# Expert routers of a two-layer decoder: the first expert group starts behind one gathered part, and the gate row is awaited where it is used

## The chip, the cores and the metric

The kernel runs on one core of a Trainium2 chip. The metric is the device time of one execution in microseconds (us). Before the change the median of three runs is 1657.12 us (1656.44 to 1658.31).

## The reference, cut to what matters

The program is a small model on 256 tokens of width 1024: two layers of a first block (an attention and convolution mixer, then a short convolution mixer, each followed by a mixture of experts), and one layer of a second block. The part around the change is the mixture of experts, which comes once in each of the two layers:

```python
def ec_moe(h, w_r, w_gate, w_up, w_down):
    cap = max(1, EC_CAPACITY * n // N_EXPERTS)            # 32 tokens for each of 16 experts
    aff = softmax(einsum("bnd,de->bne", h, w_r), axis=-1)
    gates, idx = lax.top_k(swapaxes(aff, 1, 2), cap)      # each expert picks its 32 tokens
    xs = h[bidx, idx]
    hid = silu(einsum("becd,edf->becf", xs, w_gate)) * einsum("becd,edf->becf", xs, w_up)
    ys = einsum("becf,efd->becd", hid, w_down) * gates[..., None]
    return zeros_like(h).at[bidx, idx].add(ys)
```

Each expert has three weight matrices of 1024 x 1024 float32 numbers. Both layers together read 403 MB of expert weights.

## The kernel before, in words

**Weights.** All weights of the program run through a ring of nine slots in SBUF, 2 MB each. SyncE issues one transfer for each 2 MB chunk, in the fixed order in which TensorE uses them (line 484). A transfer waits until the chunk nine places earlier is used up: TensorE's last product with a chunk counts the semaphore `chunks_used` up, and SyncE waits for that count. Nothing else paces the stream. Expert weights come in four groups of four experts, 24 chunks to a group: eight for the gate matrices, eight for up, eight for down.

**The router**, `route(l)` for layer l, is a chain between TensorE and VectorE. TensorE computes the affinities and transposes them into a PSUM bank, 16 experts by 256 tokens. VectorE copies the bank to SBUF (`affT`, line 1513), then four times takes the eight largest numbers of each row and strikes them out (lines 1516 and 1517), counts ranks (lines 1519 to 1521), and hands the ranks to TensorE, which transposes them (line 2226). VectorE copies the transposed ranks (`rankT`, line 1526) and compares them with a row of slot numbers (`lists`, line 1530): for each expert a matrix of zeros and ones that says which token stands in which of its 32 slots. It makes the lists of the first group of four experts (two instructions of 128 columns), then those of the other twelve experts (two of 384 columns). Before the copy of `rankT` VectorE also waits for `gate_in`, the arrival of the layer's gate row in `gate_bc`, which a GpSimd transfer brings and which line 1571 multiplies with.

**An expert group**, `experts(l, g)`. TensorE gathers the group's tokens by products with the lists, in four parts of two column blocks each (`gather(b)`, line 2280, full 128 x 128 products). Each part lands in a bank of its own and is scaled and shifted into `xsT`, parts 0 and 2 by VectorE (line 1550), parts 1 and 3 by ScalarE (line 770). Then come the gate matrices. The first four chunks hold two experts' rows each and are taken one at a time (`pair_chunk(..., b, pair)`, line 2251); the four experts of a group occupy 32 columns of TensorE's array each, so the chunk of pair 0 fills the first 64 columns of the array and that of pair 1 the other 64. The other four gate chunks hold one expert each and are taken in twos (`single_step`, line 2272); up and down follow in the same way. In the code before, part b + 1 is gathered ahead of the wait for part b, in every group.

GpSimd's `rank_rows` (line 1057) starts when the first group's lists are there; its result is used after the gate products.

Of the kernel before, what the change touches and what calls it, by code (L numbers as in the profile page):

```python
# [9 lines left out]
ALU = mybir.AluOpType  # L10
AX = mybir.AxisListType

P = 128
D = 1024
N = 256
NT = N // P
# [9 lines left out]
E, CAP, F = 16, 32, 1024  # L26
EG = 4
# [9 lines left out]
C_ID, C_FOX, C_COS, C_SIN, C_T, C_IOTA, C_SCAN, C_E4, C_GRP = 0, 128, 256, 320, 384, 385, 417, 673, 801  # L37
# [83 lines left out]
def build(nc, a):  # L121
    ctx = ExitStack()
    with ctx:
# [12 lines left out]
        def sem(name):  # L136
            if name not in sems:
                sems[name] = ctx.enter_context(nc.semaphore(name))
            return sems[name]
# [6 lines left out]
        cst = sb("cst", [P, C_W])  # L146
# [13 lines left out]
        sm = sb("small", [P, 256])  # L160
        scr = sb("scratch", [P, 10496])
        ps = ctx.enter_context(nc.psum_tensor("ps", [P, 8, 512], F32))
# [53 lines left out]
        onehot = at(6656, t=NT, s=E * CAP)  # L216
        affT = at(7680, n=N)
# [968 lines left out]
        def _(dve):  # L1186
# [293 lines left out]
            dve.wait_ge(sem("gate_in"), 16)  # L1480
            add_gated(0, "ev_out", (0, 1, 4, 5), ev_temp)

            def route(l):
                name = f"moe{l}"
                u = NORMS.index(name)

                def normed_tile(t):

                    dve.wait_ge(sem("norm_rstd"), 2 * u + t + 1)
                    nc.vector.tensor_scalar(rows[:, t, :], h[:, t, :], rstd[:, u, t:t + 1], None, ALU.mult)\  # L1490
                        .then_inc(sem("norm_rows"), 1)

                dve.wait_ge(sem("h_ready"), 4 * (l + 1))
                transposed(name, xT)
                normed_tile(0)

                dve.wait_ge(sem("mo_logits"), 2 * l + 1)
                nc.vector.tensor_copy(parts, ps[:, 0, 0:N]).then_inc(sem("mo_operand"), 1)
                dve.wait_ge(sem("mo_logits"), 2 * l + 2)
                dve.wait_ge(sem("norm_rstd"), 2 * u + 2)  # L1500
                for t in range(NT):
                    link.mark(nc.vector.scalar_tensor_tensor(aff[:, t, :], ps[:, 1, E * t:E * (t + 1)], rstd[:, u, t:t + 1],
                                                             router_bias, ALU.mult, ALU.add))
                link.wait()
                nc.vector.tensor_reduce(sm[:, 130:132], aff, AX.X, ALU.max, negate=True).then_inc(sem("mo_max"), 1)
                normed_tile(1)
                dve.wait_ge(sem("mo_exp"), 2 * l + 2)
                link(nc.vector.reciprocal(sm[:, 134:136], sm[:, 132:134]))
                nc.vector.tensor_tensor(aff, aff, sm[:, 134:136].unsqueeze(2).broadcast_to([P, NT, E]), ALU.mult)\
                    .then_inc(sem("mo_operand"), 1)  # L1510

                dve.wait_ge(sem("mo_affT_ps"), l + 1)
                link(nc.vector.tensor_copy(affT[0:E, :], ps[0:E, 0, 0:N]))
                for i in range(CAP // 8):
                    left = work if i else affT
                    link(nc.vector.max(sm[0:E, 144:152], left[0:E, :]))
                    link(nc.vector.match_replace(work[0:E, :], sm[0:E, 144:152], left[0:E, :], -1.0))

                link(nc.vector.tensor_scalar(smaskE[0:E, :], work[0:E, :], 0.0, None, ALU.is_lt))
                link(nc.vector.tensor_tensor_scan(rank[0:E, :], smaskE[0:E, :], smaskE[0:E, :], 0.0, ALU.add, ALU.max))  # L1520
                nc.vector.tensor_tensor(rank[0:E, :], rank[0:E, :], smaskE[0:E, :], ALU.mult).then_inc(sem("mo_operand"), 1)
                dve.wait_ge(sem("mo_operand"), 3 * l + 3)

                dve.wait_ge(sem("mo_rankT_ps"), l + 1)
                dve.wait_ge(sem("gate_in"), 32 * (l + 1))
                link(nc.vector.tensor_copy(flat(rankT), ps[:, 2, 0:NT * E]))
                def lists(t, e0, e1):

                    iota = cst[:, C_IOTA:C_IOTA + CAP].unsqueeze(1).broadcast_to([P, e1 - e0, CAP])
                    return nc.vector.tensor_tensor(onehot[:, t, CAP * e0:CAP * e1].rearrange("p (e c) -> p e c", c=CAP), iota,  # L1530
                                                   rankT[:, t, e0:e1].unsqueeze(2).broadcast_to([P, e1 - e0, CAP]), ALU.is_equal)

                for t in range(NT):
                    last = lists(t, 0, EG)
                    if l == t == 0:
                        last.then_inc(sem("mo_h"), 1)
                last.then_inc(sem("mo_lists"), 1)
                for t in range(NT):
                    last = lists(t, EG, E)
                last.then_inc(sem("mo_lists"), 1)  # L1540

            def experts(l, g):
                base = GROUP_CHUNKS[l][g]
                scale, shift = affine(f"moe{l}")
                n = g + GROUPS * l

                for b in (0, 2):
                    dve.wait_ge(sem("mo_gather"), 4 * n + (b + 1))
                    for k in (2 * b, 2 * b + 1):
                        last = nc.vector.tensor_scalar(xsT[:, k, :], ps[:, GATHER[b], P * (k % 2):P * (k % 2 + 1)],  # L1550
                                                       scale[:, k:k + 1], shift[:, k:k + 1], ALU.mult, ALU.add)
                    last.then_inc(sem("mo_xsT_dve"), 1)

                dve.wait_ge(sem("mo_affbc"), n + 1)
                dve.wait_ge(sem("mo_comb"), 4 * n + 1)
                nc.vector.scalar_tensor_tensor(sel_w, ps[:, 4, 0:N], cst[:, C_T:C_T + 1], aff_bc, ALU.is_equal, ALU.mult)\  # L1556
                    .then_inc(sem("mo_sel"), 1)
                dve.wait_ge(sem("mo_silu"), n + 1)
                used_up(dve, base + 2 * KD - 1)
                nc.vector.tensor_tensor(hid, hid, ps[:, 2:4, :].rearrange("p b f -> p (b f)"), ALU.mult)\  # L1560
                    .then_inc(sem("mo_hid"), 1)
                dve.wait_ge(sem("mo_hT_ps"), 2 * n + 2)
                if l == 0 and g > 1:
                    dve.wait_ge(sem("mem_out"), 16)
                nc.vector.tensor_copy(flat(hT[:, 0:4, :]), pb(6)).then_inc(sem("mo_hT_dve"), 1)
                for j in range(2):
                    if j:
                        used_up(dve, base + 3 * KD - 1)
                    else:
                        dve.wait_ge(sem("mo_y_half"), n + 1)  # L1570
                    nc.vector.tensor_tensor(ym[:, 512 * j:512 * j + 512], pb(4 + j), gate_bc[:, 512 * j:512 * j + 512],  # L1571
                                            ALU.mult).then_inc(sem("mo_ym"), 1)
                dve.wait_ge(sem("mo_h"), 4 * n + 1)
                for i in range(4):
                    dve.wait_ge(sem("mo_comb"), 4 * n + i + 2)
                    t, s = i // 2, slice(512 * (i % 2), 512 * (i % 2) + 512)
                    nc.vector.tensor_tensor(h[:, t, s], h[:, t, s], pb((6, 7, 4, 5)[i]), ALU.add).then_inc(sem("mo_h"), 1)
                dve.wait_ge(sem("mo_h"), 4 * (GROUPS * l + g + 1) + 1)
# [330 lines left out]
        def _(pe):  # L1909
# [323 lines left out]
            def experts(l, g):  # L2233
# [42 lines left out]
                def gather(b):  # L2276

                    for k in (2 * b, 2 * b + 1):
                        for t in range(NT):
                            last = mm(ps[:, GATHER[b], P * (k % 2):P * (k % 2 + 1)], run_slice(rows[:, t, :], k),  # L2280
                                      onehot[:, t, P * g:P * (g + 1)], start=(t == 0), stop=(t == NT - 1))
                    last.then_inc(sem("mo_gather"), 1)


                pe.wait_ge(sem("mo_h"), 4 * n + 1)
                gather(0)
                for b in range(4):
                    if b < 3:
                        gather(b + 1)
                    if b % 2:  # L2290
                        pe.wait_ge(sem("mo_xsT_act"), 2 * n + (b // 2 + 1))
                    else:
                        pe.wait_ge(sem("mo_xsT_dve"), 2 * n + (b // 2 + 1))
                    if b < 2:
                        for pair in range(2):
                            pair_chunk(0, (0, 1), xsT, 0, b, pair)
                single_step(0, (0, 1), xsT, 1)

                pe.wait_ge(sem("mo_lists"), 3 * l + 3)
# [428 lines left out]
```

## Time and profile before

| what | value |
|---|---|
| median of 3 runs | 1657.12 us |
| profiled execution, its own time | 1658.83 us |
| span of the profiled execution | 1657.0 us |
| TensorE busy | 1459.3 us, 88% of the span |
| VectorE busy | 486.3 us, 29% |
| bytes read from memory | 558.74 MB |
| mean granted clock of TensorE | 0.964 of full speed |

The span runs from the first instruction to the last; the execution's own time is 1.8 us longer, for what lies around it. Busy shares are means over stages that differ: some are paced by the weight stream, some by TensorE. All times below are counted from the start of the span. The first router's chain lies at 200 to 217 us, the second one's at 798 to 813 us.

### The profile page before, as it was taken

What the parts mean: (1) busy time and instruction counts of PE and PEld (TensorE: products, weight loads), DVE (VectorE), ACT (ScalarE), POOL (GpSimd) and SP (SyncE); (2) the same over time, 40 slices, a digit from 0 to 9 for tenths busy, and PEclk for the clock granted to TensorE, in tenths of its full rate; (3) what the DMA queues carried; (4) which work ended last, traced back from release to release, by engine and by line L of the source; (5) the groups of instructions that cost most, each with busy time, mean ns of one, the idle gap of its engine ahead of it and who ended that gap; (6) DMA issues with size and microseconds to landing.
All of it is one profiled execution on the core that took longest, in us unless ns stands there. A gap on an engine that the chain in (4) does not pass through costs nothing. (4 is left out here: it accounts for less than half of the span.)

```text
span 1657.0 us, 17609 instructions
## 1 busy us (share of the span) xinstructions
PE 1459.3 (88%) x7700; PEld 815.8 (49%) x7700; DVE 486.3 (29%) x746; ACT 338.6 (20%) x514; POOL 118.8 (7%) x113
## 2 busy tenths in 40 slices
PE   4999879888798899799798878888888999999999
PEld 2754632232242342299533323323225767788897
DVE  1787620100100000256501001001004754345443
ACT  1122500110000000233200000000003745554442
POOL 0000010000000000100100000000003044430000
PEclk8999989999989999999899999999999999999999
DMA  9989989999999999994599999999999844244410
GB/s 375 409 327 417 421 346 426 419 428 425 419 428 425 413 430 426 403 402 180 187 429 421 428 428 421 428 426 423 427 425 348 289 152 153 102 152 176 182 51 26
DMA packets 93298, 563.06 MB, mean 340 GB/s; under 512 B 8048, under 2 KB 9448, under 8 KB 53670
## 3 DMA queue, kind: packets, MB, share of 16 engines
q1 hardware_dynamic: 89504, 551.77, 81.7%
q0 software_dynamic: 2384, 9.42, 1.5%
q8 instruction: 61, 1.00, 0.2%
q10 hardware_dynamic: 1334, 0.75, 0.2%
q14 instruction: 15, 0.12, 0.0%
HBM read 558.74 MB, written 3.17 MB: 339 GB/s over the span
## 5 line engine op out<-in xcount | busy, mean ns | idle before, releaser
L2272 PE MATMUL ps<-ring,scratch 128*32 128x512 f32 x2048 | 436.9, 611 | 54.9 <-DMA ring<-in_moe_w_up 27.1
L2272 PEld LDWEIGHTS ps<-ring,scratch 128*32 128x32 f32 x2048 | 129.0, 112 | 349.7 <-issue 342.6
L2251 PE MATMUL ps<-ring,scratch 128*32 128x512 f32 x1024 | 207.7, 607 | 29.8 <-DMA ring<-in_moe_w_down 29.8
L1983 PE MATMUL ps<-ring_parts,scratch_parts 128*128 128x512 f32 x640 | 180.4, 403 | 5.0 <-DVE xT_parts L1228 1.4
L1983 PE MATMUL ps<-scratch_parts,ring_parts 128*128 128x256 f32 x704 | 146.4, 283 | 0.0
L1983 PEld LDWEIGHTS ps<-ring_parts,scratch_parts 128*128 128x128 f32 x640 | 119.4, 189 | 32.5 <-DVE xT_parts L1228 1.6
L2251 PEld LDWEIGHTS ps<-ring,scratch 128*32 128x32 f32 x1024 | 50.6, 111 | 162.6 <-issue 109.8
L625 ACT ACTIVATE ring_parts<-ring 128x2048 fp32r<-128x2048 f32 x56 | 106.4, 1919 | 93.1 <-PE ps L1983 86.6
L474 DVE TENSOR_TENSOR ring_parts<-ring,ring_parts 128x2048 fp32r<-128x2048 f32 x46 | 105.6, 2296 | 54.9 <-ACT ring_parts L625 53.9
L1983 PEld LDWEIGHTS ps<-scratch_parts,ring_parts 128*128 128x128 f32 x704 | 115.0, 189 | 0.3
L1571 DVE TENSOR_TENSOR scratch<-ps,gate_bc 128x512 f32<-128x512 f32 x16 | 11.1, 691 | 252.2 <-PE ps L2251 252.2
L1983 PE MATMUL ps<-xT_parts,ring_parts 128*128 128x256 f32 x288 | 80.5, 280 | 1.3 <-DVE xT_parts L1219 1.3
L2280 PE MATMUL ps<-scratch,rows 128*128 128x128 f32 x256 | 66.7, 422 | 14.8 <-DVE scratch L1600 5.6
L1560 DVE TENSOR_TENSOR scratch<-scratch,ps 128x1024 f32<-128x1024 f32 x8 | 9.8, 1221 | 233.1 <-PE ps L2272 233.1
L2280 PEld LDWEIGHTS ps<-scratch,rows 128*128 128x128 f32 x256 | 61.5, 327 | 33.0 <-issue 17.2
L1968 PE MATMUL ps<-ring,xT 128*128 128x512 f32 x160 | 69.5, 593 | 2.2 <-DVE xT L1207 2.2
L770 ACT ACTIVATE scratch<-ps,mod_cols,scale_cols 128x128 f32<-128x128 f32 x32 | 12.9, 454 | 281.9 <-PE ps L2280 281.9
L1983 PE MATMUL ps<-ring_parts,xT_parts 128*128 128x512 f32 x176 | 69.0, 392 | 0.0
L1556 DVE SCALAR_TENSOR_TENSOR scratch<-ps,cst,scratch 128x256 f32<-128x256 f32 x8 | 3.9, 484 | 188.2 <-ACT scratch L774 188.2
L1983 PEld LDWEIGHTS ps<-xT_parts,ring_parts 128*128 128x128 f32 x288 | 54.6, 190 | 1.8 <-issue 1.5
L782 ACT ACTIVATE scratch<-ps 128x512 f32<-128x512 f32 x8 | 4.8, 597 | 247.4 <-PE ps L2306 247.4
L1924 PE MATMUL ps<-ring,silu_c 128*32 128x512 f32 x384 | 47.5, 637 | 7.8 <-issue 6.9
(397 smaller groups left out, 1542.4 us busy)
## 6 DMA issues: line engine op xcount, KB each, us to landing
ring<-in_moe_w_gate SPq DMA_DIRECT2D x64, 2048.0 KB, 31.2
ring<-in_moe_w_up SPq DMA_DIRECT2D x64, 2048.0 KB, 19.2
ring<-in_moe_w_down SPq DMA_DIRECT2D x64, 2048.0 KB, 30.3
ring<-in_ada_w SPq DMA_DIRECT2D x24, 2048.0 KB, 20.9
ring<-in_mlp_w SPq DMA_DIRECT2D x16, 2048.0 KB, 8.9
ring<-in_sc_w_in SPq DMA_DIRECT2D x6, 2048.0 KB, 21.4
ring<-in_w_in SPq DMA_DIRECT2D x6, 2048.0 KB, 20.2
ring<-in_xattn_wkv SPq DMA_DIRECT2D x4, 2048.0 KB, 35.6
```

The source lines that it names most:

```text
L474: ops.tensor_tensor(lo, w, hi.bitcast(F32), ALU.subtract).then_inc(sem("w_split"), 1)
L625: nc.scalar.activation(hi, w, ACT.Copy).then_inc(sem("w_high"), 1)
L770: last = nc.scalar.activation(xsT[:, k, :], ps[:, GATHER[b], P * (k % 2):P * (k % 2 + 1)], ACT.Identity, scale=scale[:, k:k + 1], bias=shi ...
L782: nc.scalar.activation(flat(hT[:, 4:8, :]), pb(7), ACT.Copy).then_inc(sem("mo_hT_act"), 1)
L1560: nc.vector.tensor_tensor(hid, hid, ps[:, 2:4, :].rearrange("p b f -> p (b f)"), ALU.mult)\
L1571: nc.vector.tensor_tensor(ym[:, 512 * j:512 * j + 512], pb(4 + j), gate_bc[:, 512 * j:512 * j + 512], ALU.mult).then_inc(sem("mo_ym"), 1)
L1924: last = mm(ps[32 * j:32 * j + 32, bank, :], lhs, rhs, start=(c == k == 0), stop=(c == 3 and k == 1))
L1968: last = mm(ps[:, banks[t], col:col + width], lhs[:, k, P * t:P * (t + 1)], slot8(i)[:, k, 0:width], start=(k == 0), stop=(k == KD - 1))
L1983: last = mm(out, lhs[x], rhs[y], start=start and n == 0, stop=stop and n == 2)
L2251: last = mm(ps[32 * j:32 * j + 32, banks[half], :], src[:, k, CAP * j:CAP * (j + 1)], w[:, e, col:col + 512], start=(k == 0), stop=(k == K ...
L2272: last = mm(ps[32 * j:32 * j + 32, banks[half], :], src[:, k, CAP * j:CAP * (j + 1)], w[e][:, 0, col:col + 512], start=(k == 0), stop=(k = ...
L2280: last = mm(ps[:, GATHER[b], P * (k % 2):P * (k % 2 + 1)], run_slice(rows[:, t, :], k), onehot[:, t, P * g:P * (g + 1)], start=(t == 0), s ...
```

## The change

There are four edits.

1. The largest eight numbers are first taken from the PSUM bank itself; the copy to `affT` comes later, behind the ranks.
2. The wait for the gate row moves from the copy of the ranks to its use, the product with `gate_bc`.
3. VectorE makes the lists of the other twelve experts behind the scaling of part 0 of the first group.
4. In a layer's first group TensorE does not gather part b + 1 ahead of the wait for part b. It waits for part b, runs the chunk of pair 0, gathers part b + 1, and runs the chunk of pair 1. The other groups keep their order.

```diff
@@ route(l), VectorE
                 dve.wait_ge(sem("mo_affT_ps"), l + 1)
-                link(nc.vector.tensor_copy(affT[0:E, :], ps[0:E, 0, 0:N]))
                 for i in range(CAP // 8):
-                    left = work if i else affT
-                    link(nc.vector.max(sm[0:E, 144:152], left[0:E, :]))
-                    link(nc.vector.match_replace(work[0:E, :], sm[0:E, 144:152], left[0:E, :], -1.0))
+                    left = work[0:E, :] if i else ps[0:E, 0, 0:N]
+                    link(nc.vector.max(sm[0:E, 144:152], left))
+                    link(nc.vector.match_replace(work[0:E, :], sm[0:E, 144:152], left, -1.0))
...
                 nc.vector.tensor_tensor(rank[0:E, :], rank[0:E, :], smaskE[0:E, :], ALU.mult).then_inc(sem("mo_operand"), 1)
+                nc.vector.tensor_copy(affT[0:E, :], ps[0:E, 0, 0:N])
                 dve.wait_ge(sem("mo_operand"), 3 * l + 3)
 
                 dve.wait_ge(sem("mo_rankT_ps"), l + 1)
-                dve.wait_ge(sem("gate_in"), 32 * (l + 1))
                 link(nc.vector.tensor_copy(flat(rankT), ps[:, 2, 0:NT * E]))
...
                 for t in range(NT):
                     last = lists(t, 0, EG)
                     if l == t == 0:
                         last.then_inc(sem("mo_h"), 1)
-                last.then_inc(sem("mo_lists"), 1)
-                for t in range(NT):
-                    last = lists(t, EG, E)
                 last.then_inc(sem("mo_lists"), 1)
@@ experts(l, g), VectorE, behind the scaling of part b
                     last.then_inc(sem("mo_xsT_dve"), 1)
+                    if g == b == 0:
+                        for t in range(NT):
+                            last = lists(t, EG, E)
+                        last.then_inc(sem("mo_lists"), 1)
...
                     else:
+                        dve.wait_ge(sem("gate_in"), 32 * (l + 1))
                         dve.wait_ge(sem("mo_y_half"), n + 1)
@@ experts(l, g), TensorE
+                def gathered(b):
+
                     if b % 2:
                         pe.wait_ge(sem("mo_xsT_act"), 2 * n + (b // 2 + 1))
                     else:
                         pe.wait_ge(sem("mo_xsT_dve"), 2 * n + (b // 2 + 1))
-                    if b < 2:
-                        for pair in range(2):
+
+                gather(0)
+                for b in range(4):
+                    if g and b < 3:
+                        gather(b + 1)
+                    gathered(b)
+                    for pair in range(2):
+                        if b < 2:
                             pair_chunk(0, (0, 1), xsT, 0, b, pair)
+                        if g == pair == 0 and b < 3:
+                            gather(b + 1)
                 single_step(0, (0, 1), xsT, 1)
```

On TensorE, this is the first group of the first layer before, from the transposes of the ranks on (`MATMUL ps<-scratch,rows` is a gather, four products to a part; `ps<-ring,scratch` are products with weights, eight to a pair chunk):

```order
L2226 MATMUL ps<-cst,scratch 128x16 x2
L2280 MATMUL ps<-scratch,rows 128x128 x8
L2251 MATMUL ps<-ring,scratch 32x512 x16
L2280 MATMUL ps<-scratch,rows 128x128 x4
L2251 MATMUL ps<-ring,scratch 32x512 x16
L2280 MATMUL ps<-scratch,rows 128x128 x4
L2272 MATMUL ps<-ring,scratch 32x512 x32
```

And this is the same place of the change, whose line numbers here are one higher:

```order
L2227 MATMUL ps<-cst,scratch 128x16 x2
L2281 MATMUL ps<-scratch,rows 128x128 x4
L2252 MATMUL ps<-ring,scratch 32x512 x8
L2281 MATMUL ps<-scratch,rows 128x128 x4
L2252 MATMUL ps<-ring,scratch 32x512 x16
L2281 MATMUL ps<-scratch,rows 128x128 x4
L2252 MATMUL ps<-ring,scratch 32x512 x8
L2281 MATMUL ps<-scratch,rows 128x128 x4
L2273 MATMUL ps<-ring,scratch 32x512 x32
```

The first pair chunk stands behind one gathered part instead of two; the second and third pair chunks stand side by side, and the first and the fourth each stand alone between two gathers.

On VectorE, this is the end of the router and the start of the first group before (`scratch<-cst,scratch` are the lists, `scratch<-ps,scale_cols,mod_cols` the scaling of a part, two instructions to a part):

```order
L1519 TENSOR_SCALAR scratch<-scratch 16x256
L1520 SCALAR_TENSOR_TENSOR scratch<-scratch 16x256
L1521 TENSOR_TENSOR scratch<-scratch 16x256
L1526 COPY scratch<-ps 128x32
L1530 TENSOR_TENSOR scratch<-cst,scratch 128x128 x2
L1530 TENSOR_TENSOR scratch<-cst,scratch 128x384 x2
L1550 TENSOR_SCALAR scratch<-ps,scale_cols,mod_cols 128x128 x4
```

And of the change:

```order
L1524 TENSOR_SCALAR scratch<-scratch 16x256
L1525 SCALAR_TENSOR_TENSOR scratch<-scratch 16x256
L1526 TENSOR_TENSOR scratch<-scratch 16x256
L1527 COPY scratch<-ps 16x256
L1531 COPY scratch<-ps 128x32
L1486 TENSOR_TENSOR scratch<-cst,scratch 128x128 x2
L1546 TENSOR_SCALAR scratch<-ps,scale_cols,mod_cols 128x128 x2
L1486 TENSOR_TENSOR scratch<-cst,scratch 128x384 x2
L1546 TENSOR_SCALAR scratch<-ps,scale_cols,mod_cols 128x128 x2
```

The wide copy from the bank now stands behind the ranks, and the two wide lists stand between the scaling of part 0 and that of part 2.

## Rows read from the trace of the kernel before

**Rows 1.** The page's 40 slices: mean busy share of the DMA engines, and their rate.

```profile
DMA  9989989999999999994599999999999844244410
GB/s 375 409 327 417 421 346 426 419 428 425 419 428 425 413 430 426 403 402 180 187 429 421 428 428 421 428 426 423 427 425 348 289 152 153 102 152 176 182 51 26
```

**Rows 2.** Stretches: length, busy of five engines, PEclk, DMA share, GB/s.

```profile
221.90:226.90 5.00, 5.00 (x30) 1.41 (x28) 0.00 (x0) 0.10 (x1) 0.00 (x0) 0.85 0.12 23
247.50:745.00 497.50, 433.45 (x2105) 185.22 (x2102) 66.42 (x98) 47.52 (x77) 12.46 (x19) 0.97 1.01 420
809.00:818.00 9.00, 5.20 (x22) 4.38 (x24) 6.62 (x15) 0.70 (x2) 4.76 (x3) 0.54 0.00 0
822.00:1250.00 428.00, 364.59 (x1654) 126.44 (x1651) 27.07 (x44) 14.62 (x27) 0.00 (x0) 0.95 1.01 425
```

**Rows 3.** Timeline of SyncE's queue: issue time, and for merged issues their stretch.

```profile
225.88 2.08 SPq L484 DMA_DIRECT2D ring<-in_moe_w_up  x2
227.63 0.33 SPq L484 DMA_DIRECT2D ring<-in_moe_w_up  x1
245.06 0.81 SPq L484 DMA_DIRECT2D ring<-in_moe_w_up  x2
820.90 2.08 SPq L484 DMA_DIRECT2D ring<-in_moe_w_up  x2
840.08 0.80 SPq L484 DMA_DIRECT2D ring<-in_moe_w_up  x2
```

**Rows 4.** Timeline, first router: start, length, engine, line, idle before and its releaser.

```profile
208.21 0.41 DVE L1513 COPY scratch<-ps 16x256 f32<-16x256 f32 x1 [0.69 <-PE ps L2220]
216.26 0.19 DVE L1526 COPY scratch<-ps 128x32 f32<-128x32 f32 x1 [2.32 <-DMA gate_bc<-gate_scratch]
216.48 3.13 DVE L1530 TENSOR_TENSOR scratch<-cst,scratch 128x128 f32<-128x128 f32 x4
217.07 4.08 PE L2280 MATMUL ps<-scratch,rows 128*128 128x128 f32 x16 [2.69 <-DVE scratch L1530]
219.53 0.72 DVE L1550 TENSOR_SCALAR scratch<-ps,scale_cols,mod_cols 128x128 f32<-128x128 f32 x2
221.08 6.51 PE L2251 MATMUL ps<-ring,scratch 128*32 128x512 f32 x32
```

**Rows 5.** Timeline, second router and first gate products.

```profile
812.37 0.19 DVE L1526 COPY scratch<-ps 128x32 f32<-128x32 f32 x1 [0.54 <-PE ps L2226]
813.19 4.07 PE L2280 MATMUL ps<-scratch,rows 128*128 128x128 f32 x16 [0.91 <-issue]
817.19 5.42 PE L2251 MATMUL ps<-ring,scratch 128*32 128x512 f32 x32
822.54 2.13 PE L2280 MATMUL ps<-scratch,rows 128*128 128x128 f32 x8
824.60 5.38 PE L2251 MATMUL ps<-ring,scratch 128*32 128x512 f32 x32
832.09 0.81 ACT L770 ACTIVATE scratch<-ps,mod_cols,scale_cols 128x128 f32<-128x128 f32 x2 [13.98 <-PE ps L2280]
832.99 7.53 PE L2272 MATMUL ps<-ring,scratch 128*32 128x512 f32 x42 [0.94 <-issue]
```

**Rows 6.** Stretches of 1 us in which the granted clock rises.

```profile
223.00:224.00 1.00, 1.00 (x9) 0.17 (x8) 0.00 (x0) 0.00 (x0) 0.00 (x0) 0.81 0.00 0
817.00:818.00 1.00, 1.00 (x6) 0.29 (x6) 0.00 (x0) 0.70 (x2) 1.00 (x2) 0.85 0.00 0
```

**Rows 7.** Stretches: one chunk's transfer alone, and the stream behind its restart.

```profile
774.90:782.00 7.10, 5.83 (x25) 4.81 (x26) 5.77 (x6) 3.07 (x3) 0.00 (x0) 1.00 0.80 295
229.00:247.50 18.50, 17.55 (x97) 6.96 (x98) 0.73 (x2) 0.81 (x2) 0.00 (x0) 1.00 1.01 430
```

**Rows 8.** Groups by line, shapes apart: the same reduction from PSUM and from SBUF.

```profile
L1858 DVE TENSOR_REDUCE small<-ps 128x1 f32<-128x256 f32 x8 | 3.4, 425 | 12.3 <-PE ps L2594 12.3
L1836 DVE TENSOR_REDUCE small<-scratch 128x1 f32<-128x256 f32 x8 | 3.4, 420 | 0.3
```

More of the change, by code:

```diff
@@ L1481, in _, with lists @@
             add_gated(0, "ev_out", (0, 1, 4, 5), ev_temp)
+            def lists(t, e0, e1):
+                iota = cst[:, C_IOTA:C_IOTA + CAP].unsqueeze(1).broadcast_to([P, e1 - e0, CAP])
+                return nc.vector.tensor_tensor(onehot[:, t, CAP * e0:CAP * e1].rearrange("p (e c) -> p e c", c=CAP), iota,
+                                               rankT[:, t, e0:e1].unsqueeze(2).broadcast_to([P, e1 - e0, CAP]), ALU.is_equal)
             def route(l):
@@ L1521, in route @@
                 nc.vector.tensor_tensor(rank[0:E, :], rank[0:E, :], smaskE[0:E, :], ALU.mult).then_inc(sem("mo_operand"), 1)
+                nc.vector.tensor_copy(affT[0:E, :], ps[0:E, 0, 0:N])
                 dve.wait_ge(sem("mo_operand"), 3 * l + 3)
                 dve.wait_ge(sem("mo_rankT_ps"), l + 1)
-                dve.wait_ge(sem("gate_in"), 32 * (l + 1))
                 link(nc.vector.tensor_copy(flat(rankT), ps[:, 2, 0:NT * E]))
[L1527 to L1531, printed above, removed]
                 for t in range(NT):
@@ L2285, in experts @@
                 pe.wait_ge(sem("mo_h"), 4 * n + 1)
[L2286 to L2289, printed above, removed]
+                def gathered(b):
                     if b % 2:
```

## The prediction

> **What bounds the kernel now.** I read the 40 slices first. The DMA engines are full in nearly all slices of the two expert layers, and the reader is to see the two dips, in the sixth slice and around the nineteenth: they lie at the two routers [rows 1]. The stretches say it more sharply: from 247.5 to 745 us and from 822 to 1250 us the DMA share is 1.01, without a gap, at 420 and 425 GB/s, while just ahead of each of them the engines stand nearly still, 0.12 in the 5 us from 221.9 and 0.00 in the 9 us from 809 [rows 2]. So each expert layer is a stream of 2 MB chunks, and TensorE ends soon after the last one lands. The time of a layer is set by when the stream, once the ring is full and it has stopped, runs without a break again. The PE rows of the page tell nothing here.
>
> What starts it again stands in SyncE's issues [rows 3]. Behind the first router the chunks released by the first group go out at 225.88, 227.63 and, as fifth and sixth, at 245.06; behind the second the first goes out at 820.90 and the fifth at 840.08. First to fifth is 19.2 us in both layers.
>
> How long the stream lives on four chunks is worked out from [rows 7]. A chunk alone took 7.1 us from its issue to its last byte (295 GB/s times 7.1 us is the 2.1 MB); in the stream, at 430 GB/s, one takes 4.88 us. A restart therefore costs 2.2 us beside the bytes, and four chunks last 7.1 + 3 x 4.88 = 21.7 us from the first issue. Before, the fifth issue came 2.5 us ahead of that and nothing broke. That margin is the number to watch.
>
> **The change, part by part.**
>
> *The copy to `affT`.* It takes 0.41 us on the router's chain [rows 4] and moves behind the ranks, where VectorE was idle for 0.54 us until TensorE had transposed them [rows 5]; 0.41 fits in 0.54. If the cover were gone it would cost what it saved. Saved: 0.41 us per router. The first maximum and the first replacement now read PSUM. The same reduction of 256 numbers took 425 ns from PSUM and 420 from SBUF [rows 8], so I take nothing; both ends are within 0.05 us. The Trainium skill (VectorE: DVE Perf Modes, on the TRN2 errata) gives a fixed 120 cycles for a source in PSUM against 58 in SBUF. By that the two instructions would cost an estimated 0.13 us per router more and the sum would be 0.26 us higher; the rows, with 5 ns, decide against it.
>
> *The gate row.* In the first router VectorE sat idle for 2.32 us before the copy of `rankT`, and the DMA of the gate row ended it [rows 4]; in the second one the same copy waited 0.54 us, for TensorE [rows 5]. Saved: 1.78 us in the first router, nothing in the second. At its new place, in front of the product with `gate_bc` at the end of the group, the row has long landed.
>
> So the first lists come 2.19 us earlier in layer 0 and 0.41 us earlier in layer 1: 2.60 us.
>
> *The first gathered part.* The first weight product stood 4.0 us behind the first gather, with two parts between (217.07 to 221.08 [rows 4]); one part takes 2.06 us (822.54 to 824.60 [rows 5]). Then TensorE must now wait for the scaling of that part. VectorE's two instructions took 0.72 us [rows 4]; with the handing over on both sides I take 0.85 us, a little less than the 0.94 us that TensorE waited for ScalarE's 0.81 us [rows 5]. The first weight product starts 2.9 us behind the first gather instead of 4.0. Saved: 1.1 us per router, 2.2 us in both. The wide lists are no longer in front of the scaling; VectorE has nothing else until part 2, so they are hidden, also if they again take the better part of the 3.13 us of all lists [rows 4].
>
> *What it does to the fifth chunk.* Here lies the cost. Two pair chunks in a row took 5.35 us to the next gather (817.19 to 822.54 [rows 5]), although their releases are 1.75 us apart [rows 3]: the second runs in the other half of the array beside the first. A pair chunk alone is thus 5.35 - 1.75 = 3.6 us. Before, all four stood in twos; now one stands alone, two together, one alone. From the first weight product to the fifth chunk's release it was 840.08 - 817.19 = 22.9 us. Now: 3.6, gather 2.06, 5.35, gather 2.06, 3.6, then the last gather with its scaling, 3.1 us (822.54 to 832.99 is 10.45, less 2.06 and 5.3), then 7.1 us (832.99 to 840.08): 26.9 us. The first chunk's release stays 3.7 us behind its start, as at 820.90. First to fifth becomes 23.1 us.
>
> A side rule bears on this. The Trainium skill (TensorEngine Tiling (Array Packing), Key Properties) says that changing the tiling mode, not just the tile, drains TensorE. By it each of the two added switches between full-array gathers and 32-column products is paid in full and the sum is as I make it; if products could run on across the switch, the lone chunks would hand over 1.75 us earlier each, and the sum would be some 7 us lower. The trace agrees with the rule: the gather at 822.54 starts only as the pair ends [rows 5].
>
> 23.1 us is more than 21.7. The stream runs dry 1.4 us before the fifth issue and then pays a second restart, 2.2 us. Added: 3.6 us per router, 7.2 us. The lower end is the dry time alone, 1.4 us per router, if the restart hides; nothing in the rows shows one that hides.
>
> *The clock.* While TensorE waits in the router its granted clock falls to 1.2 GHz, half. Before, it rose again inside the first pair chunk: at 223.38 in layer 0 (0.81 of the slice, so 0.38 us of it at half) and at 817.3 in layer 1 [rows 6]. That is 6.3 and 4.1 us after the first gather; the first chunk ran for 2.3 and 0.1 us at half speed and lost half of that, 1.2 us in all. Now the chunk starts 1.1 us earlier against the gather, and there is a new pause of 0.85 us between. If the pause does not matter the rise comes 4.1 to 6.3 us after the gather, 1.2 to 3.4 us into the chunk; if it begins anew, 4.1 to 6.3 us into it. Half of that is lost: 0.6 to 3.2 us per router. I take the middle, 1.9, since no row has such a pause: 3.8 against 1.2, so +2.6 us (0.0 to +5.2).
>
> **The sum.** -2.6 - 2.2 + 7.2 + 2.6 = +5.0 us. The profiled execution took 1658.83 us (its span 1657.0 and 1.8 around it), so it would take 1663.8. It lies 1.7 us above the median, so the median to forecast is 1657.1 + 5.0 = **1662.1 us**. With the ends of the unknown terms: -4.8 + 2.8 + 0.0 = -2.0 and -4.8 + 7.2 + 5.2 = +7.6, thus 1655.1 to 1664.7. Behind the fifth chunk the releases keep their old spacing and are early for the stream, so the delay stays as it is to the layer's end, and moves all that follows.
>
> **The rivals.**
>
> *The first release alone decides* (the other side). Then the stream starts as early as the first chunk allows: -4.8 us, and with a clock that costs no more than before 1652.3 us. For it speaks that the DMA stood still until exactly that release. Against it speaks the margin: it holds only if the fifth issue comes within 21.7 us of the first, 1.4 us less than I reckon. Chance 0.12.
>
> *The same, but the clock takes it back.* No stall at the fifth chunk, and 1.9 us per router of slower first chunk: -4.8 + 2.6 = -2.2, 1654.9 us; the upper end of the clock gives +0.4. Chance 0.15.
>
> *The two middle chunks do not overlap*, because a wait for ScalarE's part stands between them now. Then another 1.75 us per router: 1665.6 us. ScalarE's 0.81 us fits into the 1.75 us before the second of them would start, which speaks against it. Chance 0.07.
>
> *The change doesn't do what it says*: behind the gate row another wait ends just as late, or the copy doesn't fit behind the ranks. Then up to 2.6 us of gain are missing: 1664.7 us. In layer 1 the same chain ran without that wait, which speaks against it. Chance 0.05.
>
> **How the numbers follow.** The forecast has a chance of 0.61. 0.2% is 3.3 us, about what a measurement of this kernel can tell from no change. Of the forecast's 0.61 the part with little clock loss and a partly hidden restart lies below +3.3, so 0.50 slower and 0.11 same. The middle chunks and the missing gain add 0.12 slower; the first release alone gives 0.10 faster and 0.02 same; with the clock 0.03 faster and 0.12 same. Together 0.13 faster, 0.25 same, 0.62 slower. The range is 1655.5 to 1664.8 us: it takes in the bounds of the clock and of the second restart and the rival in which the clock takes the gain back, and leaves out the full gain and the cases above. The likeliest case alone has 1659 to 1664.7.
>
> **What would show it.** Router: no DMA wait before the copy of `rankT` in layer 0, the first gather near 214.9 us. The first pair chunk 2.9 us behind the first gather, its release 3.7 us later plus half of the time at half clock. Then a fifth issue some 23 us behind the first, and just before it a hole in the DMA share that the kernel before does not have; the same in layer 1. I am wrong if there is no such hole, or if the clock is back before the first chunk. I am right in the place but wrong in the size if the hole is there and the clock rises sooner or later than the middle.

## The result, and the profile after

The changed kernel is slower: 1666.82 us median of 6 runs (1661.81 to 1669.20), beside 1657.03 us (1656.44 to 1658.31, 6 runs) for the kernel before on the same chip. The ratio is 1.0057, 95% interval 1.0046 to 1.0068. The forecast was +5.0 us and a range that ended at 1664.8 us; the loss is +9.8 us. The profiled execution took 1667.11 us, its span 1665.3 us, beside 1658.83 and 1657.0 before: 8.3 us. That profile's first router began 1.45 us earlier, for reasons that lie ahead of the change (last section), so 9.75 us of difference lie behind that point.

Three views of the profile after answer to the groups of before. The first is the timeline: start, length, engine, line, then the idle time ahead and what ended it. It answers to [rows 4, 5].

```profile
206.76 0.42 DVE L1521 MAX8 small<-ps 16x8 f32<-16x256 f32 x1 [0.69 <-PE ps L2221]
...
211.98 0.41 DVE L1527 COPY scratch<-ps 16x256 f32<-16x256 f32 x1
212.60 0.19 DVE L1531 COPY scratch<-ps 128x32 f32<-128x32 f32 x1 [0.22 <-PE ps L2227]
212.83 0.49 DVE L1486 TENSOR_TENSOR scratch<-cst,scratch 128x128 f32<-128x128 f32 x2
213.42 2.21 PE L2281 MATMUL ps<-scratch,rows 128*128 128x128 f32 x8 [0.93 <-DVE scratch L1486]
215.67 0.73 DVE L1546 TENSOR_SCALAR scratch<-ps,scale_cols,mod_cols 128x128 f32<-128x128 f32 x2 [2.35 <-PE ps L2281]
216.31 1.79 DVE L1486 TENSOR_TENSOR scratch<-cst,scratch 128x384 f32<-128x384 f32 x2
216.45 6.51 PE L2252 MATMUL ps<-ring,scratch 128*32 128x512 f32 x16 [0.82 <-DVE scratch L1546]
222.90 2.13 PE L2281 MATMUL ps<-scratch,rows 128*128 128x128 f32 x8
224.96 5.38 PE L2252 MATMUL ps<-ring,scratch 128*32 128x512 f32 x32
230.27 2.13 PE L2281 MATMUL ps<-scratch,rows 128*128 128x128 f32 x8
232.33 3.63 PE L2252 MATMUL ps<-ring,scratch 128*32 128x512 f32 x16
235.89 2.13 PE L2281 MATMUL ps<-scratch,rows 128*128 128x128 f32 x8
238.92 13.52 PE L2273 MATMUL ps<-ring,scratch 128*32 128x512 f32 x62 [0.90 <-ACT scratch L770]
...
814.96 2.21 PE L2281 MATMUL ps<-scratch,rows 128*128 128x128 f32 x8 [0.93 <-issue]
817.99 6.12 PE L2252 MATMUL ps<-ring,scratch 128*32 128x512 f32 x16 [0.82 <-DVE scratch L1546]
```

The four edits do what they say. The DMA wait of 2.32 us ahead of the copy of `rankT` is gone; the copy at 211.98 lies where VectorE had been idle; the wide lists run for 1.79 us while TensorE is in the first chunk. From the router's first row to the first gather it is now 6.66 us (206.76 to 213.42) instead of 8.86 [rows 4]. The cost is in the rows at 216.45 and 232.33: a chunk that stands alone took 3.63 us at full clock, and the first one 6.51 us.

SyncE's issues answer to [rows 3].

```profile
223.01 0.33 SPq L484 DMA_DIRECT2D ring<-in_moe_w_up  x1
228.63 0.33 SPq L484 DMA_DIRECT2D ring<-in_moe_w_up  x1
...
247.72 0.80 SPq L484 DMA_DIRECT2D ring<-in_moe_w_up  x2
...
824.15 0.33 SPq L484 DMA_DIRECT2D ring<-in_moe_w_up  x1
829.77 0.33 SPq L484 DMA_DIRECT2D ring<-in_moe_w_up  x1
...
848.86 0.80 SPq L484 DMA_DIRECT2D ring<-in_moe_w_up  x2
```

From the first issue to the fifth it is 24.71 us in both layers (223.01 to 247.72, 824.15 to 848.86), where it was 19.2. The second issue too comes later behind the first, 5.62 us instead of 1.75, since the first two chunks no longer run side by side and a gather stands between them. The stretches say what this does to the stream and what the clock did (columns as in [rows 2]).

```profile
222.00:223.00 1.00, 1.00 (x5) 0.11 (x1) 0.00 (x0) 0.00 (x0) 0.00 (x0) 0.85 0.00 0
239.00:240.00 1.00, 1.00 (x4) 0.24 (x6) 0.00 (x0) 0.00 (x0) 0.00 (x0) 0.68 1.11 475
242.00:243.00 1.00, 1.00 (x6) 0.24 (x4) 0.00 (x0) 0.00 (x0) 0.00 (x0) 0.61 1.15 492
245.20:249.00 3.80, 3.80 (x28) 1.16 (x26) 0.00 (x0) 0.00 (x0) 0.00 (x0) 1.00 0.44 108
250.00:747.00 497.00, 433.89 (x2104) 186.86 (x2101) 66.32 (x98) 47.49 (x77) 12.45 (x19) 0.96 1.01 420
823.00:824.00 1.00, 1.00 (x6) 0.11 (x2) 0.00 (x0) 0.00 (x0) 0.00 (x0) 0.98 0.00 0
841.00:842.00 1.00, 1.00 (x6) 0.27 (x4) 0.00 (x0) 0.00 (x0) 0.00 (x0) 0.50 0.97 410
846.00:850.00 4.00, 4.00 (x30) 1.19 (x28) 0.00 (x0) 0.00 (x0) 0.00 (x0) 1.00 0.32 74
```

The hole is there in both layers, around the fifth issue: a DMA share of 0.44 in the 3.8 us from 245.2 and 0.32 in the 4 us from 846, where the kernel before has none [rows 2, 7]. Behind it the stream runs at 1.01 and 420 GB/s as before, so nothing is won back. The clock rises in 222 to 223, near the end of the first chunk (0.85: 0.3 us of that slice still at half, thus 8.9 us behind the first gather), and by the same reading at 823.04, 8.1 us behind it. Then comes something that was not expected: at 239.37 (0.68 of that slice) it falls to half once more, until 242.78 (0.61). The same happens in layer 1, from 840.1 on (0.50 in the stretch from 841). Each fall lasts 3.4 us.

### The profile page after: what moved, and what is told of

Same layout as the page of the kernel before. It is cut to its first block and busy times, and to the rows that moved or that the text cites. A ratio compares the mean times of both kernels' runs of the same rounds, so it can differ in the third digit from the quotient of the medians.

```text
span 1665.3 us, 17615 instructions
## 1 busy us (share of the span) xinstructions
PE 1467.4 (88%) x7700; PEld 819.1 (49%) x7700; DVE 484.5 (29%) x746; ACT 338.4 (20%) x514; POOL 117.7 (7%) x113
## 5 line engine op out<-in xcount | busy, mean ns | idle before, releaser
L2273 PE MATMUL ps<-ring,scratch 128*32 128x512 f32 x2048 | 439.8, 618 | 59.4 <-DMA ring<-in_moe_w_up 29.0
L2252 PE MATMUL ps<-ring,scratch 128*32 128x512 f32 x1024 | 212.0, 612 | 28.1 <-DMA ring<-in_moe_w_down 26.3
L1984 PE MATMUL ps<-ring_parts,rows_parts 128*128 128x512 f32 x160 | 52.6, 398 | 1.3 <-DVE ring_parts L474 1.0
```

Source lines behind the costliest of these rows:

```text
L1984: last = mm(out, lhs[x], rhs[y], start=start and n == 0, stop=stop and n == 2)
L2252: last = mm(ps[32 * j:32 * j + 32, banks[half], :], src[:, k, CAP * j:CAP * (j + 1)], w[:, e, col:col + 512], start=(k == 0), stop=(k == K ...
L2273: last = mm(ps[32 * j:32 * j + 32, banks[half], :], src[:, k, CAP * j:CAP * (j + 1)], w[e][:, 0, col:col + 512], start=(k == 0), stop=(k = ...
```

## The experiments

The kernel before had a median of 1656.04 us beside the first four kernels and of 1657.05 us beside the other four. In the diffs, "-" is the change and "+" the experiment. "Start" is the first weight product of a layer, "release" the first chunk issued behind the router.

**TensorE's order of before, with the other three edits.**

```diff
                 for b in range(4):
-                    if g and b < 3:
+                    if b < 3:
                         gather(b + 1)
                     gathered(b)
-                    for pair in range(2):
-                        if b < 2:
+                    if b < 2:
+                        for pair in range(2):
                             pair_chunk(0, (0, 1), xsT, 0, b, pair)
-                        if g == pair == 0 and b < 3:
-                            gather(b + 1)
```

> The change without its fourth edit: TensorE takes the gathers and the pair chunks of the first group in the order of the kernel before; the copy behind the ranks, the gate row at its use and the lists behind the scaling of part 0 stay. Theory (the new order costs everything: it makes the fifth chunk late and costs clock): the first gather comes 2.2 us earlier in layer 0 and 0.4 us in layer 1, the fifth issue is 19.2 us behind the first, no hole in the stream, about 2.6 us faster than before, 1654.4 us. Rival (the router's edits cost too, or their gain is taken by the next wait): within 1 us of before, or slower.

It took 1653.48 us, ratio 0.9987 (0.9978 to 0.9996): the only order tried that beats both kernels. First to fifth issue, in SyncE's rows of its trace, is 19.19 us in both layers, as before.

```profile
223.14 0.33 SPq L484 DMA_DIRECT2D ring<-in_moe_w_up  x1
...
242.32 0.81 SPq L484 DMA_DIRECT2D ring<-in_moe_w_up  x2
...
817.54 0.33 SPq L484 DMA_DIRECT2D ring<-in_moe_w_up  x1
...
836.73 0.33 SPq L484 DMA_DIRECT2D ring<-in_moe_w_up  x1
```

And in its stretches the stream has no gap from 226 us on:

```profile
226.00:745.00 519.00, 455.86 (x2225) 196.01 (x2226) 68.54 (x102) 50.69 (x82) 12.45 (x19) 0.96 1.01 420
```

So the router's edits do gain, 2.6 us by the medians (0.04 to 0.22% by the interval), and the whole loss comes with the order of TensorE.

**Both pauses filled.** Two products of 128 x 128 stand in front of the waits for part 0 and for part 3, so that TensorE does not stand still there.

```diff
+            def fill(count, width):
+                for _ in range(count):
+                    mm(ps[:, 5, 0:width], ident, cst[:, 0:width], start=True, stop=True)
...
+                    if g == 0 and b in (0, 3):
+                        fill(2, P)
                     gathered(b)
```

> The change with two 128 x 128 products in each of TensorE's two pauses of the first group (behind the gather of part 0 and behind that of part 3); nothing reads their results. Theory (the pauses hold the clock down and let it fall): the clock rises within 6.3 us of the first gather as before the change, and the short second fall at half clock, 3.4 us long in both layers of the change, goes; the fifth issue comes some 23 us behind the first instead of 24.7; 3 to 6 us faster than the change, about 1662 us. Rival (the lone pair chunks, which fill half of the array, are what the clock follows): no difference from the change, 1666 to 1667 us, or slower by the 0.2 us that the products run over the pause.

It took 1661.35 us, ratio 1.0036 (1.0024 to 1.0048), so by the two ratios it won back about 3.5 us of the change's loss, by products that compute nothing. The clock rose 5.3 and 4.6 us behind the first gather, and it did not fall a second time. The fifth issue:

```profile
222.69 0.33 SPq L484 DMA_DIRECT2D ring<-in_moe_w_up  x1
...
245.70 0.80 SPq L484 DMA_DIRECT2D ring<-in_moe_w_up  x2
...
820.34 0.33 SPq L484 DMA_DIRECT2D ring<-in_moe_w_up  x1
...
843.35 0.81 SPq L484 DMA_DIRECT2D ring<-in_moe_w_up  x2
```

That is 23.01 us in both layers, the 23.1 us of the prediction. With the clock up the order alone costs 23.01 + 2.2 - 21.7 = 3.5 us per layer; the rest of the 24.71 us was clock.

**The first group behind one part, but its pair chunks in twos.**

```diff
-                    if g and b < 3:
+                    if b < 3 and (g or b == 2):
                         gather(b + 1)
                     gathered(b)
-                    for pair in range(2):
-                        if b < 2:
+                    if b < 2:
+                        for pair in range(2):
                             pair_chunk(0, (0, 1), xsT, 0, b, pair)
-                        if g == pair == 0 and b < 3:
-                            gather(b + 1)
+                    if g == b == 0:
+                        gather(1)
+                        gather(2)
```

> The change with its pair chunks in twos again: gather 0, scaling, both pair chunks of step 0, gathers 1 and 2, both pair chunks of step 1, gather 3. The first chunk still starts behind one gathered part. Theory (lone pair chunks make the fifth chunk late): fifth issue 21.3 us behind the first instead of 24.7, no dry stream or one of under 1 us; of the change's loss of 9.8 us the 7.2 us of the late chunk go, as does most of the second fall of the clock; what stays is the first chunk's half clock behind the pause; 1655 to 1659 us. Rival (the pause ahead of the first chunk is the whole loss): 1664 us or more.

It took 1660.78 us, ratio 1.0030 (1.0018 to 1.0042): slower than the 1655 to 1659 us expected, though the fifth issue came where it was expected and ahead of the end of the four chunks.

```profile
223.63 0.33 SPq L484 DMA_DIRECT2D ring<-in_moe_w_up  x1
...
244.64 0.33 SPq L484 DMA_DIRECT2D ring<-in_moe_w_up  x1
...
821.56 0.33 SPq L484 DMA_DIRECT2D ring<-in_moe_w_up  x1
...
842.58 0.80 SPq L484 DMA_DIRECT2D ring<-in_moe_w_up  x2
```

21.02 us is 0.7 us ahead of 21.7, and the stream should have run on. Its stretches show that it did not:

```profile
843.00:844.00 1.00, 1.00 (x8) 0.23 (x4) 0.00 (x0) 0.00 (x0) 0.00 (x0) 1.00 1.01 246
844.00:845.00 1.00, 1.00 (x8) 0.24 (x5) 0.00 (x0) 0.00 (x0) 0.00 (x0) 1.00 0.58 164
```

Around the issue at 842.58 the rate falls to 246 and 164 GB/s. The reading is that the 2.2 us which a transfer takes beside its bytes [rows 7] run from its issue, and that only what lies ahead of the stream's end is hidden. By that rule 2.5 us of lead cost nothing before, 0.7 us here cost 1.5 us, and 1.3 us too late cost 3.5 us in the filled kernel. What each stream really lost can be read from the 40 us behind the first issue of layer 0: the kernel before, this one, the filled one, the change.

```profile
225.88:265.88 40.00, 39.05 (x206) 13.74 (x204) 1.21 (x3) 3.50 (x5) 0.00 (x0) 1.00 0.99 410
223.63:263.63 40.00, 39.06 (x206) 15.13 (x204) 1.21 (x3) 4.30 (x7) 0.00 (x0) 1.00 0.97 393
222.69:262.69 40.00, 39.55 (x206) 15.16 (x210) 1.21 (x3) 4.30 (x7) 0.00 (x0) 1.00 0.93 372
223.01:263.01 40.00, 39.10 (x190) 14.55 (x192) 1.21 (x3) 4.30 (x7) 0.00 (x0) 0.96 0.90 356
```

At the stream's 430 GB/s [rows 7] the missing bytes are 1.6, 3.5 and 5.0 us of transfer; layer 1, with 409, 396, 374 and 356 GB/s, gives 1.2, 3.3 and 4.9. The rule asks for 1.5, 3.5 and 5.2, so it holds to 0.3 us. By the same rule the change's second issue, 1.5 us ahead of the end of a chunk that lives 7.1 us, already costs 0.7 us; that is part of the 3.5 us and not on top of it, since the fifth issue sets the sum.

What else its profile lost is clock: the first release came 6.31 and 5.71 us behind the start, as the clock rose 8.4 and 7.2 us behind the first gather. It did not fall a second time.

The prediction's rival "the first release alone decides" asked for the wrong margin: the fifth issue has to come within 19.5 us, not 21.7. The Trainium skill (DMA: Bandwidth & Descriptors, Anatomy of one DMA) gives a DMA of the GpSimd path a fixed 2.0 us beside its bytes at 436 GB/s; by this trace it is 2.2 us on SyncE's queue.

**A router that keeps TensorE warm.** Four products of 128 x 384 stand beside VectorE's search for the maxima.

```diff
                 last.then_inc(sem("mo_affT_ps"), 1)
+                fill(1, 384)
+                for done in top_done[l][0:3]:
+                    pe.wait_ge(sem("dve_steps"), done)
+                    fill(1, 384)
```

Here `top_done` holds VectorE's step behind each replacement.

> The change with four products of 128 x 384 on TensorE while VectorE takes the largest numbers, one behind each step; nothing reads their results. Theory (the first chunk runs at half clock because TensorE waited 5.4 us in the router): the clock is up or rises earlier, the first chunk's release comes 1.5 to 2.9 us sooner in each layer, 3 to 6 us faster than the change, 1661 to 1664 us; the late fifth chunk stays, first to fifth issue 23 to 24.7 us. Rival (the pause of 0.8 us in front of the chunk alone decides when the clock rises): no difference from the change, 1666 to 1667 us.

It took 1667.26 us, ratio 1.0067 (1.0055 to 1.0079): no gain, as its rival said. The stretches of the second router show why.

```profile
816.00:817.00 1.00, 0.41 (x2) 0.44 (x2) 0.49 (x2) 0.00 (x0) 0.35 (x1) 1.00 0.00 0
818.00:819.00 1.00, 0.80 (x3) 0.50 (x3) 0.16 (x1) 0.00 (x0) 1.00 (x2) 0.50 0.00 0
824.00:825.00 1.00, 1.00 (x6) 0.20 (x4) 0.00 (x0) 0.00 (x0) 0.00 (x0) 0.62 0.00 0
```

The clock was up at 816, at half again by 818, when the first gather had begun (816.59), and rose only at 824.8, 8.2 us behind that beginning. Between the last of the added products and the gather TensorE still stood idle for 0.43 and 0.93 us; whether these waits brought the clock down is not shown.

**The change once more, unedited,** beside the kernels that follow.

> The change once more, unedited, beside the next three on the same chip. Both theories: 9 to 10 us slower than before, fifth issue 24.7 us behind the first in a layer where the clock falls a second time and 23.0 us where it does not.

It took 1668.17 us (1666.11 to 1671.9), ratio 1.0071 (1.0058 to 1.0084), 11 us by the medians where 9 to 10 were expected. In its profile the second fall came in layer 1 alone, where the rise came 8.0 us behind the first gather; in layer 0 it came after 6.4 us, and first to fifth was 23.01 us. SyncE's first and fifth issue of layer 1:

```profile
826.23 0.33 SPq L484 DMA_DIRECT2D ring<-in_moe_w_up  x1
...
850.93 0.80 SPq L484 DMA_DIRECT2D ring<-in_moe_w_up  x2
```

And two stretches, of the second fall and of 150 to 200 us (the last section uses it):

```profile
150.00:200.00 50.00, 47.14 (x288) 33.45 (x287) 25.75 (x34) 19.84 (x26) 1.93 (x4) 0.90 1.02 417
...
843.00:844.00 1.00, 1.00 (x6) 0.33 (x4) 0.00 (x0) 0.00 (x0) 0.00 (x0) 0.50 0.99 410
```

**Only the first pause filled.** `b in (0, 3)` of the filled kernel becomes `b == 0`.

> The change with two 128 x 128 products in the first pause alone, behind the gather of part 0; nothing reads their results. Theory (two pauses, two clock losses): the clock rises within 6.3 us of the first gather, the first release comes 1.5 to 1.8 us sooner per layer; the second fall stays possible, so first to fifth is 23.0 or 24.7 us: 2 to 4 us faster than the change. Rival (the second fall only follows from when the first rise came): as fast as with both pauses filled, 1661 us, first to fifth 23.0 in both layers.

It took 1660.62 us, ratio 1.0024 (1.0015 to 1.0034), not slower than with both pauses filled, as its rival said. The rise came 4.9 and 4.6 us behind the first gather, and first to fifth was 23.01 us in both layers. The pause of 0.82 us behind the first part costs twice: in the first chunk, and by a late rise that a second fall can follow.

**Only the last pause filled,** `b == 3`.

> The change with two 128 x 128 products in the last pause alone, behind the gather of part 3; nothing reads their results. Theory (two pauses, two clock losses): no second fall in either layer, first to fifth 23.0 us, the first chunk's release as late as in the change (6.2 to 6.6 us behind its start): about 3.4 us faster than the change, or less where the change's other runs escape the second fall. Rival (the lone fourth chunk, not the pause, lets the clock fall): first to fifth 24.7 us, no gain.

It took 1666.49 us (1660.49 to 1666.94), ratio 1.0046 (1.0030 to 1.0063). In layer 1 the rise was as late as 8.0 us, yet the clock stayed up through the start of the single-expert chunks, and first to fifth was 23.01 us in both layers. SyncE's first and fifth issue of layer 1:

```profile
825.94 0.33 SPq L484 DMA_DIRECT2D ring<-in_moe_w_up  x1
...
848.95 0.81 SPq L484 DMA_DIRECT2D ring<-in_moe_w_up  x2
```

And a stretch of full clock some 17 us behind the first issue, where the repeated change has 0.50:

```profile
842.00:843.00 1.00, 1.00 (x6) 0.23 (x4) 0.00 (x0) 0.00 (x0) 0.00 (x0) 1.00 1.07 459
```

In the profile the last pause has a part in the second fall; its gain in time over the change is not clear, since its interval and that of the repeated change overlap.

**The order of before with a warm router.** The first experiment, with the four products of the warm router and one of 128 x 192 behind the transposes of the ranks.

```diff
                 last.then_inc(sem("mo_rankT_ps"), 1)
+                fill(1, 192)
```

> The change without its fourth edit, and with products that nothing reads while TensorE waits in the router: four of 128 x 384 behind the steps of the largest numbers and one of 128 x 192 behind the transposes of the ranks. Theory (without the pause ahead of the first chunk a clock that is up stays up): the first chunk's release comes 3.7 us behind its start in both layers, first to fifth 19.2 us, 0.5 to 1.5 us faster than the old order without these products, 1652 to 1653 us. Rival (the gathers let the clock fall again, or the products delay the router): the same or up to 1 us slower than that kernel.

It took 1655.45 us, ratio 0.9989 (0.9980 to 0.9997). It was to be 0.5 to 1.5 us faster than the first experiment and cannot be told from it: 4.20 and 3.79 us from start to release, there 4.29 and 3.81. The clock was up at the first gather, yet still spent 3.4 us at half behind it in both layers, though the last two waits ahead of the gather were only 0.26 to 0.67 us long.

## Why the prediction was wrong in its size, step by step

Each term was a difference of two rows, so each can be measured in the profiles before and after.

| term, us | predicted | layer 0 | layer 1 | measured |
|---|---|---|---|---|
| first gather earlier | -2.6 | 8.86 to 6.66 | 7.08 to 6.67 | -2.6 |
| first weight product behind it | -2.2 | 4.01 to 3.03 | 4.00 to 3.03 | -1.95 |
| start to release: half clock | +2.6 | 4.80 to 6.56 | 3.71 to 6.16 | +4.2 |
| fifth chunk late, clock up | +7.2 | 3.5 | 3.5 | +7.0 |
| fifth chunk late, second fall | 0 | 1.7 | 1.7 | +3.4 |
| sum | +5.0 | | | +10.05 |

The two rows of the fifth chunk are worked out from first to fifth (23.01 and 24.71 us) and the rule of the 2.2 us. The sum of +10.05 us stands beside 9.8 us by the medians and 9.75 us by the two profiles. So close a match is partly luck: the same sum made for the eight other kernels comes within 0.7 us of the difference of the profiles, counted from the router's first row, in five, and misses by 1.7 to 1.9 us in the other three (the repeated change and the warm router lost less than it says, the first experiment gained more).

**The copy, the gate row and the first gathered part** went as predicted. The largest eight from PSUM took 0.42 us against 0.416 us from SBUF, so it was right to price the bank at nothing. The pause for the scaling was 0.82 us (0.85 reckoned), and the first weight product came 3.03 us behind the first gather (2.9 reckoned), which gained 0.25 us less than forecast.

**The order of the chunks** went as predicted: lone chunks of 3.63 us (3.6), first to fifth 23.01 us wherever the clock stayed up (the prediction wrote 23.1; its own terms, 26.9 less 3.7, give 23.2), a hole in front of the fifth chunk, and a second restart paid in full. The middle two chunks ran side by side in 5.38 us, so that rival fell. This step holds 7.0 us of the loss. One assumption in it was off without harm to the sum, the margin: a lead under 2.2 us already costs.

**The clock is the step that failed.** In the first chunk the prediction took the middle of its range, since no row of before has such a pause; the measured +4.2 us lie near its upper end, because the rise came 8.9 and 8.1 us behind the first gather. The filled first pause, with 4.9 and 4.6 us, shows that the pause delays it. All ten profiles bear this out: in the ten layers where that pause is open (the change twice, the pairs in twos, the warm router, the last pause filled) the clock rose 6.0 to 8.9 us behind the first gather, and in the ten without it (before, the old order twice, both pauses filled, the first filled) 4.1 to 6.3 us. That term was mis-sized by 1.6 us and inside the prediction's bounds. The larger miss is another: the 23.1 us of the fifth-chunk step took the clock, once up, to stay up. It fell again at the start of the single-expert chunks, for 3.4 us in each layer, which made 23.0 into 24.7. That term was not in the sum at all, and alone it lifts the forecast to 1665.5 us, above the range.

What decides whether it falls again is settled in part. Among the layers with lone chunks and the last pause open, the second fall came in all four in which the rise had come 8.0 to 8.9 us behind the first gather, and in none of the four in which it had come 4.6 to 6.4 us behind it. With the last pause filled there was none in four layers, one of them with a rise at 8.0 us. But the kernel with its pairs in twos had a rise at 8.4 us and an open last pause of 0.94 us in layer 0, and its clock stayed up. So a late rise, a lone fourth chunk and an open last pause together went with every second fall; why the three must meet stays open.

## What to carry to other kernels

When work is reordered to release a stalled stream sooner, count the releases up to the first one that the stream cannot wait for: here the fifth, which had 0.3 us to spare over the 2.2 us that a transfer needs ahead of its bytes. Here a reorder that split work which shared TensorE's array was paid in full (3.6 us for a chunk alone, 5.4 us for two), and a pause of 0.82 us just behind the router's idle time delayed the rise of the clock by more than the pause itself. Where a clock term is uncertain, ask of every later step that assumes full speed what a fall there would cost: here 1.7 us per layer.

## What the runs showed of the hardware

The first router began between 206.4 and 211.3 us in the ten profiles, although the code ahead of it is the same in all. In the three late ones, 211.0 to 211.3 us, the clock had fallen for 10.2 us from about 173 us on: the stretch 150 to 200 us has a granted clock of 0.90 in the repeated change, above, and of 1.00 in the kernel before:

```profile
150.00:200.00 50.00, 46.84 (x315) 32.28 (x304) 29.38 (x39) 20.50 (x28) 1.92 (x4) 1.00 1.02 416
```

In these three profiles (the repeated change, the warm router, the last pause filled) the router began 2.8 to 3.1 us later than in the kernel before, and this part of their difference lies ahead of the change.

So identical work met the throttle at different points in different profiles. The six runs of the change spread over 7.4 us (1661.81 to 1669.20). Those of before spread over 1.9 us beside it but over 6.0 us (1653.90 to 1659.94, 23 runs) beside the last four kernels, so a wide spread is not the change's own. The second falls come and go between its two profiles; no run took the spread apart.
